# Filter spectra between modulation pieces and at the experts' combination, norms in the gate taps

## The diff under test

The tables that the filters need are loaded first in each layer, each layer has its own areas for them, and the other tables come later. The first sine layer, the second, the products, and the first order's spectra are computed between the chunks of the layer's first modulation piece. In layer 0 the second order's products follow it, and its spectra follow projection tiles 0 and 1. In layer 1 the second order is computed whole right after the first piece, ahead of the transposes of the combination. The spectra are copied by ScalarE without their norm; the norm is now summed per channel on a partition (16 matmuls with one column), and its reciprocal is multiplied into the three taps and the bias of the gate's convolution, the norm itself into the skip weight. Absolute values are taken with a bitwise AND. In the experts the hidden tile is written in the order in which it is computed, and TensorE's transposes read it with a stride.

```diff
             def tables(l):
                 if l == 0:
...
-                else:
-                    sp.wait_ge(z_x[l - 1], 16 * l)
-                for dst, src in ((w3s, a["hy_w3"][l]), (decay, a["decay"]), (fz, a["filter_in"]),
-                                 (fw1, a["hy_w1"][l]), (fw2, a["hy_w2"][l]),
-                                 (poolw[:], a["pool_w"][l].rearrange("g c d -> c g d"))):
-                    sp.dma_start(dst, src).then_inc(s_ldl[l], 16)
+                sp.dma_start(poolw[:], a["pool_w"][l].rearrange("g c d -> c g d")).then_inc(s_ldl[l], 16)
...
-                    if at == (at_of[("in", l, 1)] if l else RS):
+                    if at == lo:
+                        filter_tables(l)
+                    if at == at_of[("in", l, 1)]:
                         tables(l)
...
+            def filters_and_mod(l):                                  # TensorE
+                filter_in(l, 0)
+                for k in range(DK):
+                    mod(l, 0, k)
+                    if k == 1:
+                        filter_in(l, 1)
+                    elif k == 3:
+                        filters(l, 0)
+                    elif k == 5:
+                        spectra_a(l, 0)
+                spectra_b(l, 0)
+                mod_columns(l, 0)
+                filters(l, 1)
+
             pe.wait_ge(s_cs, 1)
-            for k in range(DK):
-                mod(0, 0, k)
-            mod_columns(0, 0)
+            filters_and_mod(0)
...
+            def spectra_b(l, o):
+                pe.wait_ge(f_d[l], 10 * l + 5 + 4 * o)
+                for c in range(BK):
+                    for j in range(2):
+                        mm(bank[7][:, c:c + 1], fraw[l][:, 0, j, c * P:(c + 1) * P], ones[:, 0:1],
+                           start=j == 0, stop=j == 1)
+                pe.wait_ge(f_a[l], 6 * l + 3 + 2 * o)
+                for f in range(2):
+                    for j in range(2):
+                        last = mm(bank[2 + f][:], dft_f[:, j, (2 + f) * P:(3 + f) * P], fpm[l][:, 1, j, :],
+                                  start=j == 0, stop=j == 1)
+                last.then_inc(f_p[l], 1)
...
                     proj_tile(g)
-                    filter_part(g)
+                    if l == 0 and g == 0:
+                        spectra_a(l, 1)
+                    elif l == 0 and g == 1:
+                        spectra_b(l, 1)
...
-                        last = tp(bank[4][:, k * P:(k + 1) * P], hid[:, s % 2, k * P:(k + 1) * P], ident)
+                        last = tp(bank[4][:, k * P:(k + 1) * P], hid[:, s % 2, :].rearrange("p (x k) -> p k x", k=FK)[:, k], ident)
...
                 if l + 1 < DEPTH:
...
-                    for k in range(DK):
-                        mod(l + 1, 0, k)
-                    mod_columns(l + 1, 0)
+                    filters_and_mod(l + 1)
+                    spectra_a(l + 1, 1)
+                    spectra_b(l + 1, 1)
+                    pe.wait_ge(f_a[l + 1], 6 * l + 12)
+                    pe.wait_ge(f_d[l + 1], 10 * l + 20)
                     pe.wait_ge(m_tk[l + 1], 3 * l + 4)
...
+            def spectrum_a(l, o):                                    # ScalarE
+                act.wait_ge(f_p[l], 8 * l + 4 + 3 * o)
+                A(spec[:, o, 0, :], bank[2][:, :], ACT.Copy)
+                A(spec[:, o, 1, :], bank[3][:, :], ACT.Copy).then_inc(f_a[l], 1)
...
                 if l + 1 < DEPTH:
+                    filter_sin(l + 1, 0)
+                    filter_sin(l + 1, 1)
+                    spectrum_a(l + 1, 0)
                     mod_rows(l + 1, 0)
+
+                    act.wait_ge(z_r, 1)
+                    spectrum_b(l + 1, 0)
+                    spectrum_a(l + 1, 1)
+                    spectrum_b(l + 1, 1)
                 for j in range(nt):
                     act.wait_ge(z_g[j], 32 * (l + 1))
...
+            def gate_scales(l, o):                                   # VectorE
+                pc = par[l]
+                dve.wait_ge(f_p[l], 8 * l + 5 + 3 * o)
+                link(V.tensor_copy(fnorm[:, 0, :], bank[7][:, 0:BK]))
+                link(V.reciprocal(fnorm[:, 1, :], fnorm[:, 0, :]))
+                v = pc[:, C_TAP:C_TAP + 48].rearrange("p (i c) -> p i c", i=4)[:, :, 4 + 4 * o:8 + 4 * o]
+                V.tensor_tensor(v, v, fnorm[:, 1, :].unsqueeze(1).to_broadcast([P, 4, BK]), ALU.mult).then_inc(dve_c, 1)
...
+                v = pc[:, C_SKIP + o * BK:C_SKIP + (o + 1) * BK]
+                V.tensor_tensor(v, v, fnorm[:, 0, :], ALU.mult).then_inc(f_d[l], 1)
...
+            norm_dve_mean(0, NT)
+            angle(0, 0)
             norm_dve_root(0, NT)
+            angle(0, 1)
+            taps(0, 0)
+            gate_scales(0, 0)
             mod_first(0)
...
                 norm_dve_scale(2 * l, NT)
+                if l == 0:
+                    taps(0, 1)
+                    gate_scales(0, 1)
...
                 if l + 1 < DEPTH:
+                    angle(l + 1, 0)
+                    angle(l + 1, 1)
+                    taps(l + 1, 0)
+                    gate_scales(l + 1, 0)
                     mod_first(l + 1)
+                    taps(l + 1, 1)
+                    gate_scales(l + 1, 1)
```

More of the change, by code:

```diff
@@ L172, in build, with by_layer @@
         hT = area(10240, 4096).rearrange("p (k t) -> p k t", k=DK)
[L174 to L184, removed]
+        places = [dict(w3s=0, decay=2048, fz=3072, fw1=3328, fw2=3392, fhid=4096, fang=4864, fpm=6144, fraw=8192),
+                  dict(w3s=4096, decay=6144, fz=7168, fw1=7424, fw2=7488, fang=7552, fpm=12288, fraw=18432, fhid=20480)]
+        def by_layer(name, n, rows=P):
+            return [area(p[name], n)[0:rows] for p in places]
+        w3s = by_layer("w3s", 2048, HY_H)
+        decay = [v.rearrange("p (j c) -> p j c", j=2) for v in by_layer("decay", 1024)]
+        fz, fw1, fw2 = by_layer("fz", 256, HY_E), by_layer("fw1", 64, HY_E), by_layer("fw2", 64, HY_H)
+        fhid = [v.rearrange("p (i t) -> p i t", i=3) for v in by_layer("fhid", 768, HY_H)]
+        fang = [v.rearrange("p (i t) -> p i t", i=2) for v in by_layer("fang", 512, HY_H)]
+        fpm = [v.rearrange("p (i j c) -> p i j c", i=2, j=2) for v in by_layer("fpm", 2048)]
+        fraw = [v.rearrange("p (i j c) -> p i j c", i=2, j=2) for v in by_layer("fraw", 2048)]
+        fnorm = small[:, 0:8].rearrange("p (i c) -> p i c", i=2)
         mrow = work[:, 3072:4096].rearrange("p (i c) -> p i c", i=2)
@@ L253, in build @@
         s_ldl = sems("layer_params_loaded")
+        s_ldf = sems("filter_tables_loaded")
         ring_full = [sem(f"ring_full{i}") for i in range(RS)]
@@ L285, in build @@
         y_fo = both("z_folded")
-        y_tp = sems("z_transposed")
-        y_zt = sems("z_rows_ready")
+        y_tp = both("z_transposed")
+        y_zt = both("z_rows_ready")
         y_f = sems("spectrum_ready")
@@ L295, in build @@
         b_ld = [sems("bias_loaded", 2)] * DEPTH
-        b_fix = sems("bias_masked")
+        b_fix = both("bias_masked")
         a_sc = sems("scores_ready")
@@ L714, in _, with filter_in, filters @@
             norm_pe(0, NT)
+            def filter_in(l, i):
+                if i == 0:
+                    pe.wait_ge(s_ldf[l], 16 * (7 if l == 0 else 5))
+                    mm(bank[2][0:HY_H, 0:SEQ], fw1[l], fz[l], start=True, stop=True).then_inc(f_p[l], 1)
+                else:
+                    pe.wait_ge(f_a[l], 6 * l + 1)
+                    mm(bank[3][0:HY_H, 0:SEQ], fw2[l], fhid[l][:, 1, :], start=True, stop=True).then_inc(f_p[l], 1)
+            def filters(l, o):
+                if o:
+                    pe.wait_ge(f_d[l], 10 * l + 6)
+                    pe.wait_ge(f_a[l], 6 * l + 4)
+                else:
+                    pe.wait_ge(f_a[l], 6 * l + 2)
+                    pe.wait_ge(n_a, l + 1)
+                for i in range(2):
+                    for j in range(2):
+                        last = mm(fbank[2 * i + j][:], fhid[l][:, 2, j * P:(j + 1) * P],
+                                  w3s[l][:, (2 * o + i) * BW:(2 * o + i + 1) * BW], start=True, stop=True)
+                last.then_inc(f_p[l], 1)
@@ new lines, in spectra_a @@
+            def spectra_a(l, o):
+                pe.wait_ge(f_d[l], 10 * l + 3 + 4 * o)
+                for f in range(2):
+                    for j in range(2):
+                        mm(bank[2 + f][:], dft_f[:, j, f * P:(f + 1) * P], fpm[l][:, 0, j, :],
+                           start=j == 0, stop=j == 1)
+                for j in range(2):
+                    last = mm(bank[4][0:1, :], nyq[:, j:j + 1], fpm[l][:, 0, j, :], start=j == 0, stop=j == 1)
+                last.then_inc(f_p[l], 1)
@@ L740, in spectra_a @@
[L740 to L751, removed]
@@ L1262, in mod_rows, with filter_sin, spectrum_b @@
                 A(mrow[:, i % 2, :], mbank(i)[:, :], ACT.Copy).then_inc(m_ev[l], 1)
+            def filter_sin(l, i):
+                act.wait_ge(f_d[l], 10 * l + 1 + i)
```

(80 more changed lines are left out.)

111 lines of the change are left out of this document (37 added, 74 removed).

## The computation

```python
def hyena_filter_spectrum(n, w1, b1, freq, w2, b2, w3):
    ...
    hh = jnp.sin(fr * (z @ w1 + b1))
    hh = jnp.sin(fr * (hh @ w2 + b2))
    hh = (hh @ w3).reshape(n, HY_ORDER, 2, BRANCH_WIDTH)
    hh = hh * jnp.exp(-t * deltas)[:, None, None, :]
    fwd, bwd = hh[:, :, 0], hh[:, :, 1]
    buf = jnp.concatenate([fwd, zeros, bwd[:0:-1]], axis=0)
    buf = buf / jnp.sum(jnp.abs(buf), axis=0, keepdims=True)
    return jnp.fft.rfft(buf, axis=0)

def hyena_mixer(u, short_w, short_b, w1, b1, freq, w2, b2, w3, skip):
    uc = depthwise_conv3(u, short_w, short_b)
    v, x1, x2 = jnp.split(uc, HY_ORDER + 1, axis=-1)
    z = v
    for o, gate in enumerate((x1, x2)):
        y = irfft(rfft(z, n=2 * n) * h_spec[:, o], n=2 * n)[:, :n]
        z = gate * (y + z * skip[o])
    return z

def layer(xl, xc, ...):                 # twice; in the second only xl is wanted
    ml = (silu(c) @ w_mod[l] + b_mod[l]).reshape(b, 1, 6, d)      # mc from c_ctx likewise
    hl = rms_norm(xl, norm1_g[l]) * (1.0 + ml[:, :, 1]) + ml[:, :, 0]
    xl = xl + ml[:, :, 2] * token_mixers(hl, hc, ...)             # starts with hl @ w_in
    ...
    hid = silu(h @ w_gate[e]) * (h @ w_up[e])                     # of each expert
    out = out + gates[:, e:e + 1] * (hid @ w_down[e])
```

## Where the time went without the edit

| what | value |
|---|---|
| median of 3 runs | 1869.71 us (1866.84 to 1871.14) |
| the profiled execution | 1868.69 us, span 1867.0 us |
| TensorE matmuls busy | 1573.0 us (84%) |
| VectorE busy | 871.0 us (47%) |
| ScalarE busy | 595.0 us (32%) |
| GpSimd busy | 362.4 us (19%) |
| DMA over the span | 200 GB/s mean |
| granted TensorE clock | 0.916 mean; 0.83 in 0 to 46 us, 0.64 in 1045 to 1078 us |

### Profiler output for the unedited kernel

One profiled execution on the slowest core, in us unless ns is written; L12 is line 12 of the kernel. 1 busy time (PEld: TensorE's weight loads), 2 busy tenths in 40 slices (PEclk: granted clock), 3 DMA queues, 4 the chain that ended last, 5 costly groups with the idle time before them and its releaser, 6 DMA issues. The chain is left out here.

```text
span 1867.0 us, 18880 instructions
## 1 busy us (share of the span) xinstructions
PE 1573.0 (84%) x7348; PEld 1084.6 (58%) x7348; DVE 871.0 (47%) x1248; ACT 595.0 (32%) x794; POOL 362.4 (19%) x214
## 2 busy tenths in 40 slices
PE   4899997879999977999999558889879986877873
PEld 1556676556666655788888234478559983222322
DVE  1644766641111236799999164564744333010102
ACT  2312221341111233778877241132232242000002
POOL 0223231002223311101010113244015450000000
PEclk8899998799999996999999768989789997999997
DMA  9356221002232305799999635552104545999992
GB/s 341 144 192 214 71 69 39 18 9 68 68 111 91 105 32 214 297 396 409 407 408 387 264 109 203 189 171 91 56 9 136 185 154 195 420 421 422 422 404 79
DMA packets 118542, 374.25 MB, mean 200 GB/s; under 512 B 8350, under 2 KB 70880, under 8 KB 87488
## 3 DMA queue, kind: packets, MB, share of 16 engines
q1 hardware_dynamic: 107584, 334.58, 47.5%
q0 software_dynamic: 10880, 38.61, 5.5%
HBM read 356.39 MB, written 16.78 MB: 200 GB/s over the span
## 5 line engine op out<-in xcount | busy, mean ns | idle before, releaser
L576 POOL TENSOR_TENSOR w_lo<-ring,w_hi 128x1024 fp32r<-128x1024 f32 x120 | 290.5, 2433 | 700.2 <-ACT w_hi L1280 700.1
L691 PE MATMUL bank<-h_hi,w_hi 128*128 128x512 f32 (+1 forms) x896 | 329.0, 367 | 42.0 <-DVE h_lo L1550 28.1
L692 PE MATMUL bank<-h_hi,w_lo 128*128 128x512 f32 (+1 forms) x896 | 311.1, 347 | 0.0
L693 PE MATMUL bank<-h_lo,w_hi 128*128 128x512 f32 (+1 forms) x896 | 310.8, 347 | 0.0
L691 PEld LDWEIGHTS bank<-h_hi,w_hi 128*128 128x128 f32 x896 | 175.2, 195 | 92.9 <-issue 52.1
L692 PEld LDWEIGHTS bank<-h_hi,w_lo 128*128 128x128 f32 x896 | 175.6, 196 | 23.1 <-issue 5.0
L693 PEld LDWEIGHTS bank<-h_lo,w_hi 128*128 128x128 f32 x896 | 175.4, 196 | 20.3
L1280 ACT ACTIVATE w_hi<-ring 128x1024 fp32r<-128x1024 f32 x120 | 125.1, 1052 | 110.5 <-DMA ring<-in_w_in 79.9
L691 PE MATMUL bank<-w_hi,h_hi 128*128 128x512 f32 (+1 forms) x384 | 142.6, 371 | 10.0 <-DVE w_lo L1827 5.2
L1804 DVE SCALAR_TENSOR_TENSOR mix<-mix,bank 128x512 f32<-128x512 f32 (+1 forms) x48 | 26.6, 555 | 258.8 <-PE bank L962 163.1
L692 PE MATMUL bank<-w_hi,h_lo 128*128 128x512 f32 (+1 forms) x384 | 138.9, 362 | 0.0
(11 more groups left out here) (264 smaller groups left out, 2422.0 us busy)
## 6 DMA issues: line engine op xcount, KB each, us to landing
ring<-in_w_up_e SPq DMA_DIRECT2D x54, 1024.0 KB, 9.2
ring<-in_w_in SPq DMA_DIRECT2D x52, 1024.0 KB, 7.2
mix<-in_w_gate_e SPq DMA_DIRECT2D x52, 1024.0 KB, 9.2
ring<-in_w_mod SPq DMA_DIRECT2D x48, 1024.0 KB, 7.1
mix<-in_w_down_e SPq DMA_DIRECT2D x34, 1024.0 KB, 8.8
ring<-in_w_down_e SPq DMA_DIRECT2D x30, 1024.0 KB, 8.7
ring<-in_w_branch SPq DMA_DIRECT2D x12, 1024.0 KB, 5.2
ring<-in_w_gate_e SPq DMA_DIRECT2D x12, 1024.0 KB, 7.4
```

The lines of the kernel that those rows point to most:

```text
L576: pool.tensor_tensor(w_lo[:, slot], rview(raw, 8)[:, :, x * P:(x + 1) * P], w_hi[:, slot].bitcast(F32), ALU.subtract).then_inc(w_l, 1)
L691: first = mm(dst, stat[0], mov[0], start=start, stop=False)
L692: mm(dst, stat[1], mov[0], start=False, stop=False)
L693: return first, mm(dst, stat[0], mov[1], start=False, stop=stop)
```

## Expected

TensorE was taken to bound the projection in both layers, with DMA the next limit in layer 1. The terms +19 -15 +34 -32 -2 gave +4 us, so 1874 us, between 1855 and 1892.

## On the chip

Slower: a run takes 1.0% more time than it did.

The changed kernel takes 1887.87 us (median of 4 runs, 1885.59 to 1893.19) against 1870.35 us before (4 runs, 1866.84 to 1871.14): the ratio is 1.0105, 95% interval 1.0082 to 1.0128. It is slower by 17.5 us by the medians. (The ratios in this document are estimates over all runs and can differ a little from the quotient of two medians, which is 1.0094 here.)

The account below looks back on a forecast made before the run.

Parts of the forecast that it names:

- Ahead of layer 0's projection: Layer 0, before the first projection tile: the serial filter chain ends 19 us later than the modulation columns come now; plus 19 us.
- The combination: Ahead of the combine's transposes: layer 1's two filter chains of about 29 us each, then weighing, end near 1112; plus 34 us.
- Layer 0's projection: Layer 0's projection tiles lose about 30 us of filter work but keep 11 us of spectra and 4 of stalls; minus 15 us.
- Layer 1's projection: About 38 us of filters leave layer 1's projection, but 14 one-megabyte modulation chunks in 40 us make DMA the limit; minus 32 us.
- The experts' hidden rows: In the experts, VectorE's 1094 ns strided hidden product gets 0.4 us shorter, but TensorE is nearly full; minus 2 us.
- The other side: TensorE stays at high clock through both chains: they cost 12 and 24 us, layer 1 returns 38; about 1854 us; faster 0.34.

## Afterwards

### Why the prediction was right in the range and short in the sum

**The cause.** The change is slower because it takes the filters out of a stage in which they cost TensorE's time and puts them where they stand, as one chain over TensorE, VectorE and ScalarE, ahead of what everything waits for. The kernel's lag to before grew by 19.2 us ahead of layer 0's first projection tile and by 33.6 us between the last hidden transposes of layer 0's experts and the combination's transposes. That is 52.8 us; layer 0's projection gave back 6.1 us, layer 1's projection 26.2 us, and the stage behind it 3.6 us; small differences elsewhere add up to 0.1 us, and 17.0 us stay. With the second order's filters of layer 1 left out the kernel took 24.5 us less: the transposes then came 23.8 us earlier, the length of that order's chain, though its matmuls are about 15 us of TensorE at the high clock (3.70, 3.6, 1.88, 1.95 and 3.68).

The prediction said 1874 us, 4 us more than before, in a range of 1855 to 1892 us; 1887.87 us lies in the range near its upper end. Its two costs came out as forecast and its gains did not: layer 0's projection gave 9 us less than forecast, layer 1's 6 us less, and the experts 3 us less, of which the stage behind layer 1's projection made good about 4.

**Ahead of layer 0's projection, forecast +19 us: right.** It measured 19.2 us, and 19.2 us with layer 0's filters alone moved. Nearly all of it is the chain: from the end of the first norm's matmuls to the modulation columns it was 22.0 us before and 40.9 us after. 0.7 us came ahead of it: the norm's matmuls began 1.6 us later (13.15 us in place of 11.56) and were through 0.7 us later. In all five kernels that load layer 0's filter tables first they began at 13.2 to 15.3 us, in the two others at 11.4 and 11.6. And 4.3 us of the chain are the norm's operations that stand on VectorE ahead of the second sine's angles, an order that the prediction did not mention.

**The combination, forecast +34 us: right, in part by luck.** It measured 33.6 us. The prediction's two chains of 29 us, then the weighing, end near 1112 us by the times of the trace before; with layer 0's 14 us of lag, that is the 1125.80 us of the trace. But the two chains were not 29 us each: from the copy of the last output it was 36.2 us to the second order's product, and 23.3 us from there to the weighing. The first was 6 to 7 us longer and the second 6 us shorter than forecast, and the misses cancel.

**Layer 0's projection, forecast -15 us: the step that failed most.** It gave back 6.1 us. The prediction counted 11 us of spectra and 4 us of stalls against 30 us of removed work. It put two things at nothing. The first is the clock. The first spectrum half behind tile 0 ran at the low clock (6.75 us in place of 3.6), and more low clock followed: with layer 0's filters alone moved, the same instructions took 137.3 us at a granted clock of 0.99, and 12.0 us were given back; the whole change took 143.4 us at 0.94. That is 6 of the 9 us by which the step fell short. The second is the wait for modulation chunks, which rose from 2.8 to 8.2 us (7.8 us with layer 0's filters alone moved). The prediction saw that limit in layer 1 and not in layer 0. The stall on VectorE's taps was as forecast, 3.2 us for 4.

**Layer 1's projection, forecast -32 us: the mechanism right, 6 us too much.** The prediction put the filters' share at 38 us and let a new DMA limit take 6 of them. The stage gave back 26.2 us, and the wait for modulation chunks rose by 14.6 us (from 5.6 to 20.2), so the limit was mis-sized. It is not one of bytes alone: the DMA engines' share over the stage was 0.66, and SyncE, which issues the loads, waited seven times, 58.7 us in all, for GpSimd's splits to free a slot of the ring. The next stage gave 3.6 us more at a clock of 0.98 in place of 0.93; it has the same instructions before and after, and in the other kernels with layer 1's filters moved it gave 0.7 to 3.6 us.

**The experts' hidden rows, forecast -2 us: no such gain.** VectorE's operation did get 0.41 us shorter (1094 to 680 ns), but the stage came out 0.8 us longer (293.7 to 294.5 us), as much as 64 transposes of TensorE lose that now read with the stride (273 to 285 ns each). With the old layout put back the stage took 293.7 us again; in the whole time (ratio to before 1.0087, 1.0054 to 1.0119, against 1.0105, 1.0082 to 1.0128) no difference is to be told.

**The other side, 1854 us with TensorE at its high clock through both chains: wrong in size.** Its own terms (chains of 12 and 24 us, 38 us back in layer 1) add up to 1851 us, not 1854. It was tried with 21 matmuls in idle times whose result nobody reads. They took 11 us off the kernel (5 to 17 us by the intervals; ratio to before 1.0046, 1.0023 to 1.0069), and it was still slower than before. So filling the waits is worth a good part of the net loss, though little of the 52.8 us. How much of that is the clock in the chains is less sure. In that kernel's trace layer 0 was 7.9 us ahead of the changed kernel at its pooling products, and 5.2 us of this were lost again in stages that are the same in both; layer 1's projection, with nothing added, took 5.5 us less. In the combination the granted clock rose from 0.79 to 0.93 and the transposes came 1.2 us earlier only, where the prediction had 10 us. Not all of the condition was met: between the norm and layer 0's first tile the clock was 0.88, after 0.75 in the changed kernel. The Trainium skill, "TensorE: Matmul & The Clock Gate", section "HAM oscillation — how this bites in real kernels", tells how waits between groups of matmuls let each next group start at half rate; the traces agree, with 7.19 us against 3.70 us for the same eight passes, and with 11 us won by filling the waits, but not for each wait: with layer 0's filters alone moved, a spectrum half took 3.70 us right after a wait of 3.17 us.

**What stays open.** Layer 1's filters alone moved cost 12.2 us, where the stages of the whole change's trace make it 4. The one profiled run of that kernel was the slowest of six; 4.5 us of its lag came ahead of the combination, where the moved filters begin, 35.5 us in the combination and 1.5 us behind it, and less came back than in the changed kernel (23.7 us in layer 1's projection for 26.2). The clock was lower from the combination on (0.76, 0.74 and 0.83 against 0.79, 0.81 and 0.86), which accounts for the direction. Whether that is all was not tried. In the combination with TensorE kept busy, TensorE idled 2.55 us before a modulation chunk's matmuls, and the first order's spectrum began 2.9 us after its taps were ready. The DMA engines were full at that time (421 GB/s, share 1.02), so a late chunk is likely; the profile does not name the cause, and a kernel without this wait was not tried.

### What to carry to other kernels

Moving work off a full engine is worth its busy time there, and costs its latency where it lands: follow it as a chain through all engines to the first thing that waits for its end, and compare that with what set the end of that stage before (here the gathered rows, with which the transposes began 33.6 us after the last output; with one order's chain they began after 42.3 us, with two after 66.1). A stage that loses compute may meet the next limit at once: look, in every layer, at its bytes over its new length and at who frees the buffers into which they go. And price each moved matmul at the clock that its new neighbourhood grants. A total that comes out as forecast proves little until its stages do: here a kernel met its forecast of 13 us with 7.2 us from the part that was moved.

### What the runs showed of the hardware

The granted clock after the same idle time is not the same in each trace: after 3.17 us of waiting for the same taps, eight passes of one spectrum half took 3.70 us in one kernel and 6.75 us in the other, and the stage around them 137.3 and 143.4 us. In the two other kernels with these instructions it took 143.4 and 143.0 us. From layer 0's rotary products to the router's products, where all seven kernels have the same instructions, three traces show 374.7 to 375.0 us at a clock of 0.95 or 0.96, and four 377.3 to 377.6 us at 0.94. Each kernel has one trace, so whether it goes with the kernel or with the run is open; but differences of 3 to 6 us in a stage can be this alone.

VectorE's sum of two tiles of 1024 columns, both in SBUF, took 1.22, 1.22, 3.25 and 3.27 us in the kernel before, and 1.23 us all four times in the changed kernel. Both long ones began while GpSimd made a split. Timeline of the kernel before:

```profile
94.77 6.01 POOL L576 TENSOR_TENSOR w_lo<-ring,w_hi 128x1024 fp32r<-128x1024 f32 x2 [7.97 <-ACT w_hi L1280]
95.29 3.27 DVE L1619 TENSOR_TENSOR mix<-mix 128x1024 f32<-128x1024 f32 x1
```

The Trainium skill, "SBUF — State Buffer", section "SBUF: two separate sides", says that VectorE and GpSimd share a pair of ports to SBUF, which one of them holds for a whole instruction. The trace agrees with that, but no run here tried it: the operation was moved away from GpSimd's work and measured 1.23 us there, among other changes.

A transpose of 128 by 128 on TensorE whose input elements lie 16 bytes apart took 285 ns (median), 273 ns with a plain input. The strided write of 128 by 512 on VectorE that this replaced took 1094 ns, 680 ns as a plain one.
